# Lower parts of attention on VectorE, all 132 weight pieces of GpSimd before the combining stage

## What was changed

The three buffers and the semaphores of the weight pieces are allocated once, in `Passed`, and used by the projection and by attention. Of the pieces, 66 are made in the projection, 66 in attention and none in combining. GpSimd no longer waits at the end of the projection until its stores have landed; it waits once, at the end of attention. In attention GpSimd makes no lower parts; VectorE makes all of them, at the end of units 4, 6, 8 of a tile and once at the end of unit 10.

```diff
-PREPARED = ((0, 68), (68, 110), (110, 132))
+PREPARED = ((0, 66), (66, 132), (132, 132))
 class Passed:
-    def __init__(self, nc, ctx):
+    def __init__(self, nc, ctx, w_quads, t_gu, t_dn):
         m = Memory(nc, ctx, "passed")
+        self.prep = WeightSums(m, (PREPARED[0][0], PREPARED[1][1]), w_quads, t_gu, t_dn)
...
@@ project, GpSimd
             prep.begin()
-            for n in range(*prep_range):
+            for n in range(*PREPARED[0]):
                 prep.piece(n)
-            prep.stored()
@@ attend, GpSimd
-            (split, split_b, weights: lower parts, with pieces between them)
             pool.wait_ge(zero_ok, CLEARED)
...
+            for n in range(*PREPARED[1]):
+                prep.piece(n)
             prep.stored()
@@ attend, VectorE
+            def split_keys(n):
+                dve.wait_ge(hi_ok, 2 * n + 1)
+                at = keys[low, :, own_tile(n) * P:own_tile(n) * P + P]
+                nc.vector.tensor_tensor(at, raw[low, HEADS:, :], at.bitcast(F32), ALU.subtract).then_inc(lo_ok, 1)
+            def split_a(n):
+                dve.wait_ge(hi_ok, 2 * n + 2)
                 nc.vector.tensor_tensor(q_lo[:, 0:HEADS, :], raw[:, 0:HEADS, :], q_hi[:, 0:HEADS, :].bitcast(F32),
                                         ALU.subtract).then_inc(lo_ok, 1)
+            def split_b(n):
+                dve.wait_ge(hi_b_ok, n + 1)
+                nc.vector.tensor_tensor(q_lo[:, HEADS:, :], raw_b[:], q_hi[:, HEADS:, :].bitcast(F32), ALU.subtract)\
+                    .then_inc(lo_b_ok, 1)
+            def split_cache():
+                dve.wait_ge(cache_hi, 1)
+                at = keys[low, :, CACHE * P:NEW * P]
+                nc.vector.tensor_tensor(at, cache[low, :, :], at.bitcast(F32), ALU.subtract).then_inc(cache_lo, 1)
...
                 if group_at(n, u):
                     divide(*group_at(n, u))
+                if u == 4:
+                    split_b(n)
+                if u == 6 and n < TILES:
+                    split_keys(n + 1)
+                if u == 8 and n < TILES:
+                    split_a(n + 1)
+                if (n, u) == (CACHE_TILE, 10):
+                    split_cache()
```

More of the change, by code:

```diff
@@ L181, in load_raw, with project @@
     twice(eng, raw[:, 2 * HEADS:, 0:w], qk_b[HEADS // 2:, :, c:c + w].rearrange(by_heads, p=HEAD), sem)
-def project(nc, passed, x_tiles, x_rows, w_in, gains, gains_rope, rope_rows, ident, rel, q_a, k_a, qk_b, v_all, rel_rows,
-            prep_range, w_quads, t_gu, t_dn):
+def project(nc, passed, x_tiles, x_rows, w_in, gains, gains_rope, rope_rows, ident, rel, q_a, k_a, qk_b, v_all, rel_rows):
     TILES = TOKENS // P + 1
@@ L204, in project @@
         w_lo = m.sbuf("w_lo", [P, KD, COLS], F32R)
-        prep = WeightSums(m, prep_range, w_quads, t_gu, t_dn)
+        prep = passed.prep
         spent = passed.bias[:].rearrange("p a n -> p (a n)")
@@ L689, in _, with attend @@
             prep.begin()
-            for n in range(*prep_range):
+            for n in range(*PREPARED[0]):
                 prep.piece(n)
-            prep.stored()
-def attend(nc, passed, q_a, k_a, qk_b, v_all, ka_cache, kb_cache, va_cache, vb_cache, sinks, oT,
-           prep_range, w_quads, t_gu, t_dn):
+def attend(nc, passed, q_a, k_a, qk_b, v_all, ka_cache, kb_cache, va_cache, vb_cache, sinks, oT):
     TILES = SEQ // P
@@ L883, in _ @@
                 nc.gpsimd.memset(out, value).then_inc(zero_ok, 1)
-            low = slice(HEAD, P)
             pool.wait_ge(zero_ok, CLEARED)
[L888 to L929, removed]
+            for n in range(*PREPARED[1]):
+                prep.piece(n)
             prep.stored()
@@ L1150, in divide @@
                 nc.vector.tensor_tensor(out, o_ps, r_sb[:], ALU.mult).then_inc(o_ok, 1)
[L1152 to L1157, removed]
+            low = slice(HEAD, P)
+            def split_keys(n):
[4 more added lines that the diff above has]
+                dve.wait_ge(hi_ok, 2 * n + 2)
                 nc.vector.tensor_tensor(q_lo[:, 0:HEADS, :], raw[:, 0:HEADS, :], q_hi[:, 0:HEADS, :].bitcast(F32),
                                         ALU.subtract).then_inc(lo_ok, 1)
+            def split_b(n):
[6 more added lines that the diff above has]
+                nc.vector.tensor_tensor(at, cache[low, :, :], at.bitcast(F32), ALU.subtract).then_inc(cache_lo, 1)
             def set_sinks():
@@ L1175, in set_sinks @@
                         .then_inc(sink_set, 1)
-            split_first()
+            split_keys(0)
+            split_a(0)
             dve.wait_ge(passed.bias_set, 1)
@@ L2554, in encoder_step @@
     passing = ExitStack()
-    passed = Passed(nc, passing)
+    passed = Passed(nc, passing, a["w_quads"], t_gu, t_dn)
     project(nc, passed, a["x_tiles"], a["x_rows"], a["w_in"], a["gains_in"], a["gains_rope"], a["rope_rows"], a["ident"], a["rel"],
-            scratch["q_a"], a["k_a"], a["qk_b"], a["v_all"], scratch["rel_rows"],
-            PREPARED[0], a["w_quads"], t_gu, t_dn)
+            scratch["q_a"], a["k_a"], a["qk_b"], a["v_all"], scratch["rel_rows"])
     attend(nc, passed, scratch["q_a"], a["k_a"], a["qk_b"], a["v_all"], a["ka_cache"], a["kb_cache"], a["va_cache"],
-           a["vb_cache"], a["sinks"], scratch["oT"], PREPARED[1], a["w_quads"], t_gu, t_dn)
+           a["vb_cache"], a["sinks"], scratch["oT"])
     passing.close()
```

## The program it belongs to

```python
h = rms_norm(x)
qa, ka, va, qb, kb, vb = split(h @ w_in)          # QK-norm; rotary for mixer B
oa = softmax(qa @ ka.T * SCALE + bias[distance]) @ va   # 8 heads, own chunk of 64 + 8 before
ob = sink_softmax(qb @ kb.T * SCALE, sinks) @ vb        # 8 query heads, 2 key heads, own chunk + 2 before
x = x + concat(oa, ob) @ w_out
gate, up = split(rms_norm(x) @ w_gate_up)
x = x + (silu(causal_conv3(gate)) * up) @ w_down
```

## Where the time went without the edit

| | before |
|---|---|
| median of 3 runs | 2521.15 us (2515.17 to 2521.86) |
| profiled execution, its own time | 2519.03 us |
| its span | 2517.2 us |
| busy: TensorE matmul, weight load | 2383.2 us (95%), 2231.7 us |
| busy: VectorE, ScalarE, GpSimd | 1701.1 us (68%), 1158.9 us (46%), 991.1 us (39%) |
| mean granted TensorE clock | 0.984 |
| attention, first to last score product | 483 to 904 us |

### Its profile

How to read it: one execution, slowest core, us unless ns; L and a number is a source line. 1 busy time by engine, 2 the same in 40 slices (tenths; PEclk the granted TensorE clock), 3 DMA queues, 4 the chain that set the end, 5 groups by cost and what they waited for, 6 DMA issues and landing times. The chain is left out here.

```text
span 2517.2 us, 44860 instructions
## 1 busy us (share of the span) xinstructions
PE 2383.2 (95%) x15773; PEld 2231.7 (89%) x15773; DVE 1701.1 (68%) x3540; ACT 1158.9 (46%) x2656; POOL 991.1 (39%) x1145
## 2 busy tenths in 40 slices
PE   6999999799989969989999999999999999999997
PEld 4888888678878859988899999989999998999997
DVE  7666666477657656767766667767666677676665
ACT  6332332387767743335434444544444354344333
POOL 1888888667788878811320000223000021000001
PEclk9999999799989989999999999999999999999999
DMA  7776776776767669888786666968666687766665
GB/s 258 217 221 213 208 232 185 199 179 175 185 168 201 167 231 332 300 310 292 240 295 217 212 215 207 330 229 315 222 211 213 216 292 242 223 215 216 219 207 182
DMA packets 318379, 578.24 MB, mean 230 GB/s; under 512 B 35474, under 2 KB 167938, under 8 KB 318034
## 3 DMA queue, kind: packets, MB, share of 16 engines
q1 hardware_dynamic: 278000, 425.89, 53.2%
q0 software_dynamic: 39728, 149.36, 18.6%
q10 hardware_dynamic: 434, 0.20, 0.0%
HBM read 444.81 MB, written 132.10 MB: 229 GB/s over the span
## 5 line engine op out<-in xcount | busy, mean ns | idle before, releaser
L2171 PE MATMUL ffn_x<-carry_big 128*128 128x352 f32 x2508 | 459.0, 324 | 11.5 <-PEq L62 5.9
L2171 PEld LDWEIGHTS ffn_x<-carry_big 128*128 128x128 f32 x2508 | 411.0, 189 | 17.8 <-issue 13.8
L2171 PE MATMUL ffn_z<-ffn_h_hi_S,carry_big 128*128 128x352 f32 x1056 | 276.2, 324 | 14.0 <-DVE carry_big L2316 7.6
L365 PE MATMUL project_z<-project_w_hi,project_h_hi 128*128 128x512 f32 (+3 forms) x680 | 256.0, 376 | 19.1 <-DVE project_w_lo L538 14.8
L365 PE MATMUL project_z<-project_w_hi,project_h_lo 128*128 128x512 f32 (+3 forms) x680 | 252.3, 371 | 0.0
L365 PE MATMUL project_z<-project_w_lo,project_h_hi 128*128 128x512 f32 (+3 forms) x680 | 252.3, 371 | 0.0
L2070 POOL TENSOR_TENSOR carry_x<-carry_x,carry_work 128x352 f32<-128x352 f32 x48 | 52.2, 1087 | 502.5 <-DVE carry_work L2434 444.1
L2316 DVE TENSOR_TENSOR carry_big<-carry_w_raw,carry_big 128x512 fp32r<-128x512 f32 (+2 forms) x413 | 225.4, 553 | 0.6 <-ACT carry_big L2252 0.4
L2064 POOL DMA_DIRECT2D carry_work<-h_sums_scratch x8 | 4.4, 552 | 560.4 <-DVE ffn_y_lo_S L2338 556.0
L2171 PEld LDWEIGHTS ffn_z<-ffn_h_hi_S,carry_big 128*128 128x128 f32 x1056 | 186.6, 188 | 19.7 <-DVE carry_big L2316 19.6
L2252 ACT ACTIVATE carry_big<-carry_w_raw 128x512 fp32r<-128x512 f32 (+2 forms) x413 | 195.7, 501 | 4.7 <-PEq L62 4.5
(11 more groups left out here) (258 smaller groups left out, 6449.3 us busy)
## 6 DMA issues: line engine op xcount, KB each, us to landing
carry_big<-t_gu_scratch SPq DMA_DIRECT2D x264, 512.0 KB, 4.1
carry_big<-t_dn_scratch SPq DMA_DIRECT2D x240, 256.0 KB, 3.3
carry_w_raw<-w_gu SPq DMA_DIRECT2D x198, 256.0 KB, 4.2
t_gu_scratch<-project_quads POOLq DMA_DIRECT2D x68, 512.0 KB, 4.5
carry_w_raw<-w_dn SPq DMA_DIRECT2D x180, 128.0 KB, 3.4
project_quads<-w_quads POOLq DMA_DIRECT2D x68, 256.0 KB, 4.3
carry_w_raw<-w_o SPq DMA_DIRECT2D x24, 512.0 KB, 5.8
t_dn_scratch<-attend_quads POOLq DMA_DIRECT2D x22, 512.0 KB, 4.5
```

Of the source, the lines that this page charges most:

```text
L365: last = nc.tensor.matmul(z[c][0:w, 0:width], h[:, k, 0:w], ww[:, k, first:first + width], start=(k == 0 and h is hi and ww is w_hi), stop ...
L2171: mm = nc.tensor.matmul(bank[:, 0:SUB], weights(c)[:, wp, k, :], (hi, lo)[a][name][:, 1 if short else k, :], start=first and k == 0 and (w ...
```

## Expected

The prediction took TensorE to bound attention and combining, so only its waits could be won: 2521 us less 25 us of gains plus 14 us of VectorE cost gave 2510 us, range 2495 to 2530.

## Timing with the edit

Run time went up by 1.2%.

| | before | after |
|---|---|---|
| median | 2520.78 us (2515.17 to 2521.86, 4 runs) | 2551.47 us (2546.6 to 2555.1, 4 runs) |
| ratio | | 1.0125, 95% interval 1.0109 to 1.0142 |
| span of the profiled execution | 2517.2 us | 2553.3 us |
| first score product of attention | 483.2 us | 478.9 us |
| first to last score product | 420.2 us | 462.8 us |

What follows compares the result with a forecast made beforehand.

Steps and rivals of the forecast that it cites:

- What bounds the stages: Attention and combining: TensorE bounds both, busy 24.53 of 26.00 us in a tile and 145.16 of 148.00 us; only waits winnable.
- The gains, 25 us in all: Attention, its start and combining: fewer TensorE waits, the clock, an earlier stage change and no pieces in combining save 25 us.
- 19 us and 2 us for the clock: Attention: TensorE's waits for GpSimd's lower parts all go, 19 us; the granted clock's dip at the long wait recovers, 2 us.
- The earlier change of stage: Projection to attention: without the wait for the stores to land, the stage changes some 3 us sooner.
- Combining without pieces: Combining: it loses 22 pieces, but TensorE idles there for less than 3 us, so the gain is 1 us.
- Why GpSimd's lower parts were late: Attention: TensorE's waits come because a lower part stands behind weight pieces in GpSimd's order; all go, 19 us.
- The cost, 0.9 us per tile and 14 us in all: Attention: VectorE takes 3.95 us more per tile, 64 us over 16; part falls into its waits for TensorE, 14 us is lost.
- The way to the other side: Attention: the chain from maximum to exponential to scores has no slack; two thirds of 64 us reach TensorE, giving 2539 us.
- The 66 pieces end before attention does: GpSimd in attention: 66 pieces at about 5.8 us each take 383 of 421 us, so they end before it.

## Afterwards

### Why the prediction was wrong

The change made the kernel 31 us slower (2551.5 against 2520.8 us, ratio 1.0125), where 2510 us was forecast. The main cause: the subtractions for the lower parts that VectorE took over stood, at the ends of units 4, 6 and 8 of each tile, between one maximum and the next that was due, and the exponentials and the scores of later units wait for these maxima. Cut down to one column in the same places, the kernel took 2497.2 us; so the length that was cut cost 54 us, and it was 51.9 us of VectorE's busy time (346.94 less 295.06): nearly all of it reached the time. Moved in full to units 3, 7 and 11, into VectorE's waits for TensorE ahead of the copy of the reciprocals, it took 2506.8 us; in the same units but behind the copy, 2584.5 us.

- **What bounds the stages** (TensorE, so that only its waits can be won or lost): it held in part. Attention grew by 42.6 us, most of it idle time of TensorE. But 13.7 us are more busy time for the same products (396.0 against 382.3 us), which the prediction took as fixed. The mean granted clock was 0.94 instead of 0.96; by an estimate from these figures, 382.3 x (0.96 / 0.94 - 1), that makes some 8 us of them, and the rest is not told apart.
- **The gains, 25 us in all**: the sum came out, in part by luck. With the subtractions cut down to one column, the kernel is 25 us faster than before (2497.2 against 2522.4 us), although the short ones still took 17.3 us of VectorE. The waits for GpSimd's lower parts are gone, and attention became 13.4 us shorter in that run, where 19 us and 2 us for the clock had been set down. The earlier change of stage gave 4.3 us against 3. Combining without pieces gave 6.7 us against 1, and this made up for the rest. The 1 us had been taken from a stretch of 148 us in which TensorE was busy for 145; over the whole stage it was busy for 192.8 of 197 us before and 189.0 of 190 after, so idle and busy time both shrank. With 22 pieces back in combining the stage took 196.0 us again.
- **Why GpSimd's lower parts were late**: the prediction had them behind weight pieces in GpSimd's order. For the longest wait, 11.3 of the 19 us, that is not the whole reason. GpSimd first stood idle for ScalarE, which had yet to make the high part of the cache's keys:

```profile
POOL attend_keys L927 <- ACT attend_keys L1089: 8.9, 1, 8.9
```

Then came the lower parts of the cache's keys and of the tile's keys, 2.90 and 2.87 us, one piece of 5.7 us, and only then the lower part that TensorE was waiting for, 2.37 us. One lower part stood behind another that was not ready.

- **The cost, 0.9 us per tile and 14 us in all**: this is the step that failed. It measured 54 us at the least, 56 us in attention alone, 3.3 us for each of the 17 tiles. The prediction saw that the ends of units 4 and 6 come ahead of VectorE's wait for TensorE, and that VectorE runs nearly back to back there, and yet let three quarters of 3.95 us fall into idle time.
- **What the cost left out.** VectorE's busy time in attention rose by 73.2 us (273.7 to 346.9), not by 64. Its durations for one subtraction were taken from the two subtractions at the start of attention, 1.49 and 1.23 us, when GpSimd only cleared memory. Beside GpSimd's pieces they took 1.84 and 1.38 to 1.39 us on average; with that arithmetic left out they were back at 1.49 and 1.22 to 1.23 us, and the kernel took 2540.4 us, about 11 us less. The Trainium skill, SBUF — State Buffer, section "SBUF: two separate sides", says that a VectorE operation with two SBUF inputs and a GpSimd operation that reads SBUF take a shared port pair in turn, one blocking the other. The trace agrees: the subtractions, with two SBUF inputs, were stretched, and the maxima out of PSUM were not (825 and 824 ns). The prediction also didn't look at where ScalarE makes the high parts: VectorE waited 18.7 us for those of the keys (without the one at the start of attention) and 10.3 us for those of mixer A's queries. With all three subtractions one unit later these waits were gone and the kernel took 2521.8 us, 30 us less, though the work's place changed with them; how the 30 us divide is not told apart.
- **The way to the other side** (no slack between maximum, exponential and scores, two thirds of 64 us lost, 2539 us): the right mechanism, and still too small: 54 us or more in place of 43. It counted the subtractions at their undisturbed length and a third of them as free, and next to nothing was free.
- **The 66 pieces end before attention does**: they did, the last store being issued at 897.5 us, with the last score at 941.7 us. They took about 6.4 us each (66 of them from 478.4 to 898.6 us), not 5.8, and still fitted because attention had become longer.

### What to carry to other kernels

On an engine that goes through its work in order, a moved operation costs by where it stands: the same subtractions gave 2507, 2522, 2551 or 2584 us (ahead of VectorE's waits for TensorE; one unit later; as changed; in the units of the first, but behind these waits). The best place here was right ahead of an instruction that waits for another engine anyway, with the inputs already made and the result not yet due: at the very end of a tile it was due at once, and TensorE waited 21.3 us for it. A busy share says little on this: VectorE was 81% busy (340.5 of 418 us) in the run that was faster than before, and 75% busy (346.9 of 463 us) in the slower kernel.

### What the runs showed of the hardware

After the change TensorE's granted clock fell within attention without a long stall. Two neighbouring stretches of 5 us show it, and two later ones in which it did not fall (TensorE busy first, the granted clock behind the five engines):

```profile
670.00:675.00 5.00, 3.46 (x25) 2.69 (x24) 4.93 (x10) 3.28 (x7) 4.40 (x6) 0.99 0.32 98
675.00:680.00 5.00, 5.00 (x54) 4.50 (x53) 3.54 (x5) 2.87 (x6) 4.68 (x7) 0.67 1.13 288
...
710.00:715.00 5.00, 2.81 (x24) 2.25 (x22) 3.54 (x7) 3.90 (x12) 4.51 (x6) 1.00 0.47 134
715.00:720.00 5.00, 5.00 (x67) 4.52 (x65) 3.60 (x4) 2.95 (x8) 4.50 (x6) 1.00 1.04 222
```

TensorE was busy for 3.46 us of the first, none of its waits between 655 and 680 us was longer than 0.8 us, and in the second it was granted 0.67 on average: 0.50, which is 1.2 GHz, from 675 to 678 us, and 1.00, which is 2.4 GHz, again from 679 us, while it was busy throughout. From 710 to 715 us it was busy for less, 2.81 us, and kept 1.00 there and in the next stretch. So the fall does not follow from the busy time of the stretch before it alone, and what else decides is not shown here.

Unexpected, too, was that pieces on GpSimd lengthen combining by about 6 us. ScalarE's waits for the loads of `w_o` go with it; first before the change, then with the subtractions ahead of the copy and no pieces in combining:

```profile
ACT carry_big L1461 <- DMA carry_w_raw<-w_o: 17.7, 4, 10.9
ACT carry_big L1439 <- DMA carry_w_raw<-w_o: 3.0, 2, 2.2
```

With the pieces back in combining it was 16.8 us, and in the six runs without them 3.0 to 4.0 us. Combining moved 318 GB/s before the change and 240 after it. This points to loads that land later beside the transfers of the pieces; no run here takes the pieces' arithmetic and their transfers apart.
